# A hybrid decoder layer: the place of the row gather in Pool's program for each expert

## What was changed

The gather for expert j + 4 is issued at the head of Pool's part for expert j, right behind the scatters of expert j - 1. It first waits until PE has transposed the rows of expert j, which frees the buffer. Ahead of fetching the columns for expert j + 1, Pool waits for the scatters of expert j - 3, which use the same buffers; before, it waited at its head for those of expert j - 4. A semaphore `free` is counted up and nobody waits for it.

```diff
--- before.py
+++ after.py
@@ -308,7 +308,7 @@
         for name in "init aneg q kT att cv dt xz scT bcT bc bx hup ch hst norm ssmT cnt part slots et over".split():
             T[name] = sem("m_" + name)
         E_ = {}
-        for name in ("turn xa xd up sil hid dn ya yd idx").split():
+        for name in ("turn xa xd up sil hid dn ya yd idx free").split():
             E_[name] = sem("e_" + name)
         V = {}
         for name in ("turn xe up sil hid dn ye").split():
@@ -1602,11 +1602,16 @@
             def pool_expert(group, w, left=NE):
 
                 j = RING * group + w
-                if left <= NE - RING:
-                    pool.wait_ge(e_out[w], 32 * group)
+                pool.wait_ge(E_["idx"], j + 2)
+                if left > RING:
+                    pool.wait_ge(E_["turn"], j + 1)
+                    pool.sem_inc(E_["free"], 1)
+                    gather(xg[w], idx_in[w], e_x[w])
+                pool.wait_ge(T["slots"], 2)
+                if 1 < left < NE or left == NE and w == RING - 1:
+                    pool.wait_ge(e_out[(w + 1) % RING], 32 * (group + (w + 1) // RING))
                 pool.wait_ge(E_["ya"], j + 2)
                 pool.wait_ge(E_["yd"], j + 2)
-                pool.wait_ge(E_["idx"], j + 2)
                 if left > 1:
                     ins = fetch_out((w + 1) % RING, expert(w + 1, group))
                 if left > RING + 1:
@@ -1614,8 +1619,6 @@
                 if left > 1:
                     ins.then_inc(E_["idx"], 1)
                 scatter(yo[w], w, e_out[w])
-                if left > RING:
-                    gather(xg[w], idx_in[w], e_x[w])
 
             pool.wait_ge(T["slots"], 2)
             pool.wait_ge(t_out, 16 * (TILES + 1))
```

## What the kernel has to compute

```python
def hier_moe(x, w_grp, b_grp, w_exp, b_exp, w_gate, w_up, w_down):
    t = x.reshape(bt * L, D)
    g_top, g_idx = lax.top_k(softmax(t @ w_grp + b_grp), 1)            # 1 of 4 groups
    e_logits = take_group((t @ w_exp + b_exp), g_idx)                  # its 8 experts
    e_top, e_idx = lax.top_k(softmax(e_logits), 2)                     # 2 of the 8
    gate = g_top * (e_top / jnp.sum(e_top, axis=-1, keepdims=True))
    combine = einsum('tk,tke->te', gate, one_hot(g_idx * 8 + e_idx, 32))
    hid = silu(einsum('td,edf->tef', t, w_gate)) * einsum('td,edf->tef', t, w_up)
    y = einsum('tef,efd->td', hid * combine[:, :, None], w_down)

def trunk_layer(...):
    h = x + concat(attention, ssm) @ w_out
    return h + hier_moe(rms_norm(h, norm2), ...)
```

## Baseline

| What | Value |
|---|---|
| time, median of 3 runs | 812.96 us (812.08 to 813.54) |
| the profiled execution | 815.63 us, span 813.6 us |
| busy in the whole span | PE 91%, DVE 57%, ACT 34%, POOL 37% |
| stretch 706.6 to 752.4 us (six rounds) | PE busy 38.65 us of 45.80, DMA share 0.86 at 278 GB/s |
| stretch 775.35 to 801.2 us | PE busy 25.17 us of 25.85, DMA share 0.41 at 76 GB/s |
| PE waiting for gathers, 603 to 776 us | 27.3 us in 23 waits |
| granted TensorE clock in both stretches | 1.00 |

### One profiled run, no edit

The page is one execution under the profiler, slowest core; times in us unless marked ns, Lnnn a source line. Parts: engine busy times, 40 slices in busy tenths (PEclk is TensorE's granted clock), DMA queues, the critical chain, the costliest instruction groups (busy, mean ns, idle before and its releaser), DMA issues.

```text
span 813.6 us, 13104 instructions
## 1 busy us (share of the span) xinstructions
PE 737.7 (91%) x4344; PEld 533.9 (66%) x4344; DVE 460.4 (57%) x1219; ACT 273.5 (34%) x654; POOL 302.5 (37%) x365
## 2 busy tenths in 40 slices
PE   5999999999999999999959999993998888888894
PEld 2968585867777786945535553562877767767773
DVE  1679789797979797978524774655222222222221
ACT  1453544545354555355312331211222212212221
POOL 0243343423234334322000331002476566566564
PEclk9999999999999999999979999985899999999998
DMA  9900303030302901033774887112689888888842
GB/s 313 342 27 4 104 1 106 1 106 0 105 0 63 279 7 52 0 116 104 225 248 157 302 262 263 43 52 63 198 292 290 266 281 281 265 286 277 267 100 35
DMA packets 63451, 125.77 MB, mean 155 GB/s; under 512 B 20756, under 2 KB 33076, under 8 KB 63260
## 3 DMA queue, kind: packets, MB, share of 16 engines
q1 hardware_dynamic: 47252, 99.86, 36.4%
q0 software_dynamic: 13824, 16.97, 9.1%
q10 hardware_dynamic: 2336, 8.46, 2.6%
HBM read 109.83 MB, written 49.90 MB: 196 GB/s over the span
## 4 chain that ended last, share of the span: by engine, by line
issue 21%; DMA 21%; PE 19%; DVE 17%; POOL 7%; DVEq 5%; POOLq 5%; SPq 2%; ACT 2%; ACTq 0%
DMA cum_rows<-t_dram,idx_in 9%; DMA tT<-t_dram,idx_in 8%; DVE cv L1040 7%; PE bank L1732 7%; PE bank L2058 4%; PE bank L1665 3%; POOLq L1529 2%; POOL rstd L1486 2%; PE bank L2064 2%; POOLq L1485 2%; DVEq L899 2%; POOL cv L1530 2%; DMA x<-t_dram,idx_in 2%; PE bank L1756 1%; DVEq L1038 1%
## 5 line engine op out<-in xcount | busy, mean ns | idle before, releaser
L1732 PE MATMUL bank<-w_out_sb,mix_back 128*128 128x512 f32 x256 | 121.0, 617 | 8.6 <-DMA x<-in_x_prompt 8.6
L2058 PEld LDWEIGHTS bank<-w_arena 128*128 128x128 f32 x992 | 118.2, 195 | 15.6 <-issue 14.3
L2058 PE MATMUL bank<-w_arena 128*128 128x128 f32 x992 | 118.4, 279 | 0.9 <-ACT w_arena L831 0.9
L1732 PEld LDWEIGHTS bank<-w_out_sb,mix_back 128*128 128x128 f32 x256 | 47.8, 196 | 61.5 <-issue 52.5
L1484 POOL TENSOR_TENSOR stat<-stat,eps 128x1 f32<-128x1 f32 (+4 forms) x35 | 9.5, 273 | 176.5 <-ACT junk L656 103.3
L1674 PE MATMUL bank<-w_arena,tT 128*128 128x512 f32 (+1 forms) x192 | 73.3, 537 | 1.6 <-DVE tT L1024 1.6
L1674 PE MATMUL bank<-w_arena,xT 128*128 128x512 f32 (+1 forms) x192 | 71.6, 526 | 0.0
L1040 DVE SCALAR_TENSOR_TENSOR cv<-raw,par,cv 128x128 f32<-128x128 f32 x192 | 68.7, 419 | 2.4
L1427 DVE TENSOR_TENSOR w_arena<-w_arena,bank 128x128 f32<-128x128 f32 x32 | 9.2, 288 | 103.2 <-ACT w_arena L836 103.2
L2064 PE MATMUL bank<-w_arena 128*128 128x512 f32 x124 | 58.9, 597 | 0.7 <-DVE w_arena L1427 0.7
L1714 PEld LDWEIGHTS bank<-xT,w_arena 128*128 128x128 f32 x512 | 58.4, 192 | 0.5
(11 more groups left out here) (322 smaller groups left out, 1249.0 us busy)
## 6 DMA issues: line engine op xcount, KB each, us to landing
w_arena<-in_w_gate SPq DMA_DIRECT2D x31, 512.0 KB, 5.1
w_arena<-in_w_up SPq DMA_DIRECT2D x31, 512.0 KB, 7.3
w_arena<-in_w_down SPq DMA_DIRECT2D x31, 512.0 KB, 14.9
x<-in_x_prompt SPq DMA_DIRECT2D x16, 512.0 KB, 5.5
w_arena<-in_w_in SPq DMA_DIRECT2D x3, 2048.0 KB, 14.2
mix_back<-in_x_prompt_by_channel SPq DMA_DIRECT2D x8, 512.0 KB, 3.9
cum_rows<-cum_dram SPq DMA_DIRECT2D x8, 512.0 KB, 4.6
mix_dram<-mix SPq DMA_DIRECT2D x8, 512.0 KB, 5.2
```

The costliest lines, as they stand in the source:

```text
L1732: ins = pe.matmul(bank[out_bank(i, c)][:, :], mix_back[tile % 2][:, k, :], w_out[:, k, 512 * c:512 * c + 512], start=k == 0, stop=k == KC - 1)
L2058: ins = pe.matmul(out[:, a * P:(a + 1) * P], gu[:, a, k, :], xgT[w % 2][:, k, :], start=k == 0, stop=k == KC - 1)
```

## Measured

About level: a run takes 0.47% less time than it did.

The changed kernel takes 807.11 us (median of 10 runs, 806.37 to 809.78), the kernel before 811.33 us beside it (10 runs, 808.98 to 813.54). The ratio is 0.9953, 95% interval 0.9938 to 0.9967: faster by 0.3% to 0.6%, some 4 us. The profiled execution took 806.44 us, its span is 804.5 us.

The account below looks back on a forecast made before the run. The prediction took full DMA engines, one round of traffic per 7.6 us, as the bound; an extra round of lead, spent once and falling a little short, took about 6.5 us off 813, giving 806.5 us, with 797 to 811 at 8 in 10.

Parts of the forecast that it names:

- PE waited for gathers: Expert stage: PE waits 1.16 us a round before the transposes; if latency stayed, all 23 waits, 27.3 us, would go.
- The gather's latency would not stay at 14.1 us: DMA queue: gathers issued 6.24 us apart landed 7.6 us apart, so engines look full and latency grows about one round.
- about 790 us if the engines had room: Faster case for the whole kernel: should the DMA engines have room, the time falls to about 790 us.
- The extra round of lead is spent once: Expert stage: PE runs at 6.4 us a round for five or six rounds more, then waits; worth up to 7.6 us.
- A part of it would be lost: Gain a little under 7.6 us: Pool waits for scatters of three experts before (13.4 us), last weights (15.0 us) come later.
- the slower outcome: Deeper queue delays weights and the scatter wait holds Pool, 0.2 us in each of 20 rounds: 817 us; slower 0.06.
- Then PE waits again, for the gathers.: Expert stage, after five or six rounds: PE waits again once the gather's latency has grown by about one round.
- 8.7 us for all but the gather: Gather loop's remainder: transposes, down matmuls, scaling and Pool's two scatters, 3 x 7.60 - 14.1; over four rounds, 5.7 us each.
- The sum, 813 less 6.5 us: Whole kernel: 813 us before, less about 6.5 us gained, gives 806.5 us; faster by over 0.2% at 0.85.

## Review

### Why the prediction was right in its sum, and which step missed

**PE waited for gathers, and moving them would take those waits away if nothing else changed.** Right. Before, 27.3 us of waits in 23 rounds; after, none for gathers.

**The gather's latency would not stay at 14.1 us, because the DMA engines are full at one round of traffic per 7.6 us.** Right, and this is the main cause of the small gain. The gather takes 20.2 us after the change, and the rounds from expert 11 on are 7.55 us, against 7.63 us before. What is full is not all 16 engines: the mean share is 0.86, and in each round looked at it falls near one half (0.52 to 0.55) while transfers are in flight. Each expert has about 64 rows in 128 slots, packed in the lower partitions. With the same rows spread over all partitions, no byte less moved, the changed kernel took 780.2 us instead of 807.1, PE had no wait for a DMA left, and the traffic rose from 281 to 336 GB/s. The kernel before went from 812.6 to 784.6 us by the same spreading. So where the rows lie sets the limit of the stage, by the load of the busier DMA engines as far as the shares tell (no view names single engines), and an earlier issue cannot lift it. The prediction put the time at about 790 us if the engines had room; spreading made that room, and the time fell further.

**The extra round of lead is spent once, five or six rounds at PE's pace, worth up to 7.6 us.** Right: five more rounds at 6.24 us (the forecast had 6.4 us for PE's own work), 6.6 us ahead at their end, in expert 10, and the gather's latency up from 14.2 to 20.3 us by then. At expert 28 it is 7.7 us; the last 1.1 us came mostly from two shorter rounds in between and not from the lead. With the gather put back to its old place from round 16 on, the kernel was 7.0 us ahead just before and 1.6 us one round later, in one wait of 5.1 us. With the new place from round 16 on only, it gained 3.6 us in three rounds and then no more. In that run the gathers behind the switch took 17.1 to 17.7 us at once, instead of 14.0 us, which used up 3.4 us of the round. How much is gained in all when the queue is already full stays open: the trace of that run shows 2 to 4 us, its ratio is 0.9951 (0.9934 to 0.9969).

**A part of it would be lost, because Pool waits for scatters and the last weights come later.** Half right. The weights did it: the kernel before runs the last rounds from expert 28 on without a wait, the changed one still waits for the down weights of experts 28 and 29, about 1.1 us each, in rounds of 7.6 us against 6.3 us, and its lead falls from 7.7 to 5.0 us. The chain that ended last in the changed kernel shows the load for expert 29, 23.0 us from issue to landing:

```profile
751.90 22.96 DMA w_arena<-in_w_down
774.86 0.14 issue
775.00 3.81 PE bank L2061 x32
```

The scatter wait did not: Pool stands there 33.9 us in sum, and without it the kernel took 808.7 us, no less than with it. Nor did the slower outcome come, 0.2 us more in each of 20 rounds by late weights and this wait: the rounds of the middle are no longer than before.

**Then PE waits again, for the gathers.** This step missed, if by little. The prediction closed the loop over the gather, four rounds with 8.7 us for all but the gather, and named no such limit for the weights. The weights have three rounds, 3 x 7.55 = 22.6 us from their issue to their use, and their 15.0 us grew to 22.3 us in the same full engines. They reached their limit first: all 21.8 us of PE's new waits are for the down weights. The gathers are close behind. Four rounds less 8.7 us would leave them 21.5 us, but the new wait for scatters stands in the same loop with 33.9 / 20 = 1.7 us, which leaves 19.8 us. The gather issued at 629.56 us took 20.3 us and so landed at 649.9 us, 0.4 us before its transposes:

```profile
629.56 1.07 POOL L1592 DMA_INDIRECT cum_rows<-t_dram,idx_in  x1 [0.30 <-issue]
...
650.25 1.06 PE L1668 MATMUL bank<-con,cum_rows 128*128 128x128 f32 x8
```

With the new place from round 16 on only, it was the gathers, at 20.2 us, that PE waited for. The sum hardly felt the miss, since both limits lie about one round above the latencies of before (19.8 to 21.5 against 14.1 us, 22.6 against 15.0 us).

The sum, 813 less 6.5 us, was taken from the one median of 813; measured beside the kernel before at 811.3 us, the gain is 4.2 us by the medians and 5.0 us in the traces. The gain was oversized by about 2 us: the five rounds gave what was expected, the end gave back 2.7 us. That the forecast of 806.5 us still lies 0.6 us from the measured 807.1 us is in part luck, as the 813 us it started from was 1.7 us high.

### What to carry to other kernels

When a transfer is waited for, compare how far apart its issues are with how far apart its landings are. If the landings keep their distance while the issues come closer, the queue is full, and issuing earlier is worth its lead once, not in every round. A mean DMA share below one does not rule that out: look at it in stretches of half a microsecond, and where it falls near one half with transfers in flight, the load may be uneven between the engines. Then try the rows spread over the partitions (here this alone gave 28 us, from 812.6 to 784.6 us, and the earlier gather alone 4 us). Close the loop over every transfer that the same engines carry, and not only over the one that is waited for today: here the weights took the gather's place.

### What the runs showed of the hardware that I had not expected

- Where the filled rows lie decides how fast a partly empty indirect DMA goes beside other traffic. Gather issued at its old place: rows packed in the lower half 14.1 us and 275 GB/s in all, rows spread 11.0 to 11.6 us and 314 GB/s. Gather issued a round earlier: packed 20.2 us and 281 GB/s, spread 11.3 us and 336 GB/s. This agrees with the partition map of the Trainium skill ("DMA: Bandwidth & Descriptors", section "The descriptor swizzle"), by which the lower 64 partitions belong to eight engines.
- With several transfers on one semaphore, the landing of the first may say little. In the changed kernel the gate weights seem to land in 5.2 us and the down weights, of the same size and issued about 0.9 us later, in 22.3 us. A likely reading is that quick engines count up for the later transfers before slow ones have done the first; no view shows the counts of single engines. The Trainium skill (the same page, section "Why a DMA increments its semaphore by 16 and not by 1") says that early completions of a second transfer can fill the count of the first; these rows agree with it. The last of the group is the one to read, as PE waits for all three.
- One wait of 5.1 us on PE, ahead of the transposes at 708.26 us, cost more than itself. The granted clock, in three stretches of the run that put the gather back to its old place from round 16 on:

```profile
700.00:704.00 4.00, 3.14 (x29) 2.94 (x27) 0.29 (x1) 0.28 (x1) 2.51 (x6) 1.00 1.00 343
...
708.00:711.00 3.00, 2.74 (x10) 2.23 (x11) 0.69 (x1) 0.60 (x1) 0.00 (x0) 0.50 0.50 148
...
714.00:716.00 2.00, 2.00 (x20) 2.00 (x20) 0.00 (x0) 0.00 (x0) 0.95 (x5) 1.00 0.95 309
```

The granted clock was 0.50, the 1.2 GHz level, after that wait, the eight transposes took 1.98 us instead of 1.15 us, the down matmuls 3.08 us instead of 1.88 us, and from 714 us on it was 1.00, 2.4 GHz, again. The next round took 8.25 us, with no wait for a DMA in it, against 6.24 us at 1.00. The waits of up to 1.5 us in the other rounds, from 620 to 775 us of the changed kernel, left the clock at 1.00.
